# Strassen's identity in the second MLP's down product

**Trace summary.** One profiled execution on the slowest core, in us unless ns is written; L12 is line 12 of the kernel. 1 busy time (PEld: TensorE's weight loads), 2 busy tenths in 40 slices (PEclk: granted clock), 3 DMA queues, 4 the chain that ended last, 5 costly groups with the idle time before them and its releaser, 6 DMA issues.

```text
span 1176.6 us, 16519 instructions
## 1 busy us (share of the span) xinstructions
PE 1158.9 (98%) x6124; PEld 942.9 (80%) x6124; DVE 702.0 (60%) x1078; ACT 478.4 (41%) x858; POOL 24.8 (2%) x23
## 2 busy tenths in 40 slices
PE   7999999999999999999999999999999999999997
PEld 6877776698888888888898886678988888888886
DVE  6786577777877887843886336848633323324335
ACT  7754444555134134234541114835632432422431
POOL 0000000000000000000000004300000000000000
PEclk9999999999999999999999999999999999999999
DMA  9412211237766776734424221222422323323301
GB/s 316 132 52 72 72 50 41 73 121 255 235 230 216 244 236 208 224 108 165 139 76 152 72 72 47 92 90 72 144 90 90 109 88 95 113 81 104 116 12 71
DMA packets 77770, 146.36 MB, mean 124 GB/s; under 512 B 7938, under 2 KB 11906, under 8 KB 77698
## 3 DMA queue, kind: packets, MB, share of 16 engines
q1 hardware_dynamic: 54258, 99.12, 25.5%
q10 hardware_dynamic: 23440, 46.28, 12.2%
HBM read 142.46 MB, written 2.13 MB: 123 GB/s over the span
## 4 chain that ended last, share of the span: by engine, by line
PE 88%; DVE 6%; ACT 3%; issue 2%; DMA 1%; ACTq 0%; DVEq 0%
PE gemm L1119 25%; PE gemm L1120 25%; PE gemm L1121 25%; PE aux L1367 1%; PE gemm L1407 1%; PE aux L1160 1%; PE gemm L1408 1%; PE gemm L1409 1%; PE aux L1647 1%; PE aux L1615 1%; PE gemm L1317 1%; DVE nmax L2232 1%; DVE w_lo L1736 1%; PE aux L1119 1%; DMA x_turned<-in_x_turned 1%
## 5 line engine op out<-in xcount | busy, mean ns | idle before, releaser
L1119 PE MATMUL gemm<-xt_hi,w_hi 128*128 128x512 f32 (+1 forms) x704 | 254.4, 361 | 0.3 <-DVE xt_lo L1726 0.3
L1120 PE MATMUL gemm<-xt_lo,w_hi 128*128 128x512 f32 (+1 forms) x704 | 253.5, 360 | 0.0
L1121 PE MATMUL gemm<-xt_hi,w_lo 128*128 128x512 f32 (+1 forms) x704 | 253.5, 360 | 0.0
L1736 DVE TENSOR_TENSOR w_lo<-w_raw,w_hi 128x1024 fp32r<-128x1024 f32 (+1 forms) x175 | 206.8, 1209 | 35.9 <-ACT w_hi L870 30.0
L870 ACT ACTIVATE w_hi<-w_raw 128x1024 fp32r<-128x1024 f32 x124 | 124.1, 1050 | 211.5 <-PE gemm L1121 135.9
L1119 PE MATMUL gemm<-w_hi,ht_hi 128*128 128x512 f32 (+1 forms) x512 | 198.9, 388 | 0.0
L1121 PE MATMUL gemm<-w_hi,ht_lo 128*128 128x512 f32 (+1 forms) x512 | 198.4, 387 | 0.0
L1120 PE MATMUL gemm<-w_lo,ht_hi 128*128 128x512 f32 (+1 forms) x512 | 198.4, 387 | 0.0
L1119 PEld LDWEIGHTS gemm<-xt_hi,w_hi 128*128 128x128 f32 x704 | 132.7, 189 | 20.8 <-DVE xt_lo L1726 0.5
L1121 PEld LDWEIGHTS gemm<-xt_hi,w_lo 128*128 128x128 f32 x704 | 132.7, 188 | 19.9
L1120 PEld LDWEIGHTS gemm<-xt_lo,w_hi 128*128 128x128 f32 x704 | 132.7, 188 | 19.9
(11 more groups left out here) (262 smaller groups left out, 1388.5 us busy)
## 6 DMA issues: line engine op xcount, KB each, us to landing
wm<-in_w_mod ACTq DMA_DIRECT2D x64, 512.0 KB, 4.7
w_raw<-in_w_up SPq DMA_DIRECT2D x32, 512.0 KB, 4.1
w_raw<-in_w_down SPq DMA_DIRECT2D x32, 512.0 KB, 5.7
w_raw<-in_w_mlp_in SPq DMA_DIRECT2D x32, 512.0 KB, 3.7
w_raw<-in_w_mlp_out SPq DMA_DIRECT2D x32, 512.0 KB, 4.6
w_raw<-in_w_in SPq DMA_DIRECT2D x31, 512.0 KB, 4.6
w_raw<-in_w_out SPq DMA_DIRECT2D x16, 512.0 KB, 3.9
x<-in_x SPq DMA_DIRECT2D x4, 512.0 KB, 5.5
```

What stands on the lines that cost most here:

```text
L1119: pe.matmul(bank, lh, rh, start=(k == 0), stop=False)
L1120: pe.matmul(bank, lh, rl, start=False, stop=False)
L1121: mm = pe.matmul(bank, ll, rh, start=False, stop=(k == KT - 1))
L1736: dve.tensor_tensor(w_lo[slot(s)][:, ks, 0:width], raw[q][:, :, 0:width], w_hi[slot(s)][:, ks, 0:width].bitcast(F32), ALU.subtract).then_i ...
```

**Old kernel.**

- measured time, median of 3: 1178.24 us
- span of the profiled execution: 1176.6 us
- TensorE matmul (PE) busy: 1158.9 us, 98%
- VectorE (DVE) busy: 702.0 us, 60%
- ScalarE (ACT) busy: 478.4 us, 41%
- GpSimd (POOL) busy: 24.8 us, 2%
- PE's part of the chain that ended last: 88%
- HBM traffic, mean over the span: 123 GB/s

**Reference program.**

```python
def _sq_relu_mlp(h, w1, w2):
    return jnp.square(jax.nn.relu(h @ w1)) @ w2

y_x = _sq_relu_mlp(_modulate(x, g_pre_mlp[l], sh2, sc2), w_mlp_in[l], w_mlp_out[l])
x = x + gt2 * _rmsnorm(y_x, g_post_mlp[l])
```

**Modification.** In the first three chunks of this MLP the down product, hidden (512 x 1024) times weights (1024 x 1024), is taken as a 2 x 2 product of blocks by the Winograd form of Strassen's identity: seven block products instead of eight. Each block product is 256 x 512 x 512, so 2 x 4 x 3 = 24 matmuls, as many as a tile of before. Its operands are blocks or sums of blocks: four sums of weight blocks (t1 to t4) and four of hidden blocks (s1 to s4), made in float32 by VectorE and then split as before. Products p1 and p5 stay in PSUM over the three chunks, in the `aux` banks; the other five are added up in SBUF and merged during the last chunk, which takes its down product plainly. The products of a chunk are put between the up tiles, two in the same chunk and five in the next. Hidden activations are kept as float32 (`h2`) and split part by part into two buffers in turn. Up weights come in units of 1024 x 256 columns (two DMAs) into one slot of w_hi and w_lo, whose halves are used in turn; down weights use the halves of the other slot. The loops over chunks are written out.

```diff
...
 
 
+PRODUCTS = ("p1", "p7", "p5", "p6", "p2", "p4", "p3")
+ADDED = ("p7", "p6", "p2", "p4", "p3")
+W_SUMS = ("t1", "t3", "t2", "t4")
+H_SUMS = ("s3", "s1a", "s1b", "s2", "s4")
+FAST = NCH - 1
+
+
+W_HALF = {"p1": 1, "p7": 0, "p5": 0, "p6": 1, "p2": 0, "p4": 1, "p3": 0}
+W_BEFORE = {"p1": (1, "p4"), "p7": (1, "p3"), "p5": (0, "p7"), "p6": (0, "p1"), "p2": (0, "p5"), "p4": (0, "p6"),
+            "p3": (0, "p2")}
+
+
+def product_n(i, p):
+
+    return len(PRODUCTS) * i + PRODUCTS.index(p)
...
+def mlp2_steps():
+
+    out = []
+    for i in range(NCH):
+        for c in range(8):
+            out.append(("up", i, c))
+            if i and c < 4:
+                out += [(p, i - 1, 0) for p in (("p5", "p6"), ("p2",), ("p4",), ("p3",))[c]]
+            if i < FAST and c in (4, 5):
+                out.append(("p1" if c == 4 else "p7", i, 0))
+    return out
+
...
 
+        R = top[0]
         raw = [place(f"w_raw{q}", [P, UK, NC], F32) for q in range(UQ)]
+        raw_u = [at(f"raw_u{v}", [P, 4, 256], F32, R + 4 * K * v) for v in range(2)]
+        raw_z = raw[2:4]
...
+
+        h2 = at("h2", [P, 8, S], F32, H)
+        part_hi = [at(f"part_hi{r}", [P, 4, 256], F32R, H + 16 * K + 8 * K * r) for r in range(2)]
+        part_lo = [at(f"part_lo{r}", [P, 4, 256], F32R, H + 20 * K + 8 * K * r) for r in range(2)]
+        h2_hi = at("h2_hi", [P, 8, S], F32R, H + 16 * K)
+        h2_lo = at("h2_lo", [P, 8, S], F32R, H)
 
         A = region(16)
...
         prob_t = [at(f"prob_t{i}", [P, 4, P], F32, T + 4 * K + 2 * K * i) for i in range(2)]
+        part_sum = at("part_sum", [P, 4, 256], F32, T)
+        sum6 = at("sum6", [P, 2, NC], F32, T + 4 * K)
...
         v_2 = at("v_2", [P, TT, S], F32, E + 8704)
+        raw_x = [at(f"raw_x{v}", [P, UK, NC], F32, E + 4 * K * v) for v in range(2)]
+        raw_y = [at(f"raw_y{v}", [P, UK, NC], F32, E + 8 * K + 4 * K * v) for v in range(2)]
...
@@ -458,6 +547,20 @@
...
+        def part_of(p):
+
+            if p == "p1":
+                return h2[:, 0:4, 0:256]
+            if p in ("p2", "p4"):
+                return h2[:, 4:8, 0:256] if p == "p2" else h2[:, 4:8, 256:S]
+            return part_sum[:]
 
...
@@ -542,7 +645,91 @@
                     sp.wait_ge(bias_added, 2 * (NH // 2 * n + j) + 2)
...
+            def up_half(i, u):
+
+                src = t["w_mlp_in_2"].rearrange("(u k p) n -> u p k n", k=4, p=P)
+                for v in range(2):
+                    if (i, u) == (0, 2):
+                        sp.wait_ge(unit_split, 4 * SLAB_MLP2 + v + 1)
+                    else:
+                        sp.wait_ge(up_lo, up_unit_n(i, u, v) - 2)
+                    c0 = i * D + u * 256
+                    sp.dma_start(raw_u[v][:], src[v, :, :, c0:c0 + 256]).then_inc(up_loaded[v], 16)
...
+            def load_b11(i):
+                for v in range(2):
+                    if i:
+                        sp.wait_ge(down_lo, down_n(i - 1, "p4", v))
+                    else:
+                        sp.wait_ge(gemm_done, TILE_OUT2 + 1)
+                    sp.dma_start(raw_x[v][:], down_quarter(i, 0, 0, v)).then_inc(x_raw[v], 16)
+
+            def load_b12(i):
+                for v in range(2):
+                    if i:
+                        sp.wait_ge(w_summed, w_sum_n(i - 1, "t4", v))
+                        sp.wait_ge(down_lo, down_n(i - 1, "p2", v))
+                    sp.dma_start(raw_y[v][:], down_quarter(i, 0, 1, v)).then_inc(y_raw[v], 16)
+
+            def load_b21(i):
+                for v in range(2):
+                    sp.wait_ge(down_lo, down_n(i, "p7", v))
+                    sp.dma_start(raw_y[v][:], down_quarter(i, 1, 0, v)).then_inc(y_raw[v], 16)
+
+            def load_b22(i):
+                for v in range(2):
+                    if i:
+                        sp.wait_ge(down_lo, down_n(i - 1, "p3", v))
+                    else:
+                        sp.wait_ge(unit_split, 4 * SLAB_MLP2 + 2 + v + 1)
+                    sp.dma_start(raw_z[v][:], down_quarter(i, 1, 1, v)).then_inc(z_raw[v], 16)
...
+            slab(SLAB_MLP2, t["w_mlp_in_2"], 0, NC)
+            up_half(0, 2)
+            load_b22(0)
+            up_half(0, 3)
+            for i in range(NCH):
+                if i:
+                    up_half(i, 1)
+                    up_half(i, 2)
+                    if i < FAST:
+                        load_b12(i)
+                        load_b11(i)
+                    else:
+                        plain_unit(0, 0)
+                        plain_unit(0, 1)
+                    up_half(i, 3)
+                    if i < FAST:
+                        load_b22(i)
+                    else:
+                        plain_unit(0, 2)
+                        plain_unit(0, 3)
+                if i < FAST:
+                    load_b21(i)
+                    up_half(i + 1, 0)
+            for e in range(UQ):
+                plain_unit(1, e)
 
             stored = 0
...
@@ -1084,24 +1271,140 @@
...
+            def up_high(i, u, vs=range(2)):
+
+                for v in vs:
+                    act.wait_ge(up_loaded[v], 16 * (4 * i + u - 1))
+                    act.wait_ge(up_done, 2 * (4 * i + u - 1))
+                    act.activation(w_hi[1][:, 4 * v:4 * v + 4, 256 * (u % 2):256 * (u % 2) + 256], raw_u[v][:],
+                                   ACT.Copy).then_inc(up_hi, 1)
...
+            def down_high(i, p):
+
+                back, before = W_BEFORE[p]
+                for v in range(2):
+                    if p == "p1":
+                        act.wait_ge(x_raw[v], 16 * (i + 1))
+                    elif p == "p2":
+                        act.wait_ge(y_raw[v], 16 * (2 * i + 2))
+                    elif p == "p3":
+                        act.wait_ge(z_raw[v], 16 * (i + 1))
+                    else:
+                        act.wait_ge(w_summed, w_sum_n(i, {"p7": "t3", "p5": "t1", "p6": "t2", "p4": "t4"}[p], v))
+                    if i >= back:
+                        act.wait_ge(down_done, down_n(i - back, before))
+                    else:
+                        act.wait_ge(gemm_done, TILE_MLP2)
+                    src = (raw_z if p == "p3" else raw_y if p in ("p7", "p2") else raw_x)[v]
+                    k = 4 * W_HALF[p] + UK * v
+                    act.activation(w_hi[0][:, k:k + UK, :], src[:], ACT.Copy).then_inc(down_hi, 1)
...
+            def part_high(i, p):
+
+                n = product_n(i, p)
+                if n >= 2:
+                    act.wait_ge(down_done, 2 * (n - 1))
+                if p in ("p1", "p2", "p4"):
+                    act.wait_ge(h2_made, 8 * i + (4 if p == "p1" else 8))
+                else:
+                    act.wait_ge(h_summed, h_sum_n(i, {"p7": "s3", "p5": "s1b", "p6": "s2", "p3": "s4"}[p]))
+                act.activation(part_hi[n % 2][:], part_of(p), ACT.Copy).then_inc(parts_hi, 1)
+
+            def relu_2(i, c):
+
+                n = 8 * i + c + 1
+                act.wait_ge(up_done, n)
+                if i:
+                    act.wait_ge(h_summed, h_sum_n(i - 1, "s2" if c < 4 else "s4"))
+                act.activation(h2[:, c, :], gp[mlp2_bank("up", i, c, 0)][:], ACT.Relu).then_inc(h2_relu, 1)
+                act.wait_ge(h2_relu, n)
+                act.activation(h2[:, c, :], h2[:, c, :], ACT.Square).then_inc(h2_made, 1)
...
+            for i in range(NCH):
+                if i:
+                    relu_2(i - 1, 7)
+                    up_high(i, 1, [0])
+                    part_high(i - 1, "p5")
+                    up_high(i, 1, [1])
+                    part_high(i - 1, "p6")
+                relu_2(i, 0)
+                if i:
+                    down_high(i - 1, "p2")
+                    part_high(i - 1, "p2")
+                    down_high(i - 1, "p4")
+                    part_high(i - 1, "p4")
+                relu_2(i, 1)
+                up_high(i, 2)
+                if i:
+                    down_high(i - 1, "p3")
+                    part_high(i - 1, "p3")
+                relu_2(i, 2)
+                if 0 < i < FAST:
+                    down_high(i, "p1")
+                elif i:
+                    plain_high(0, 0)
+                    plain_high(0, 1)
+                relu_2(i, 3)
+                if i < FAST:
+                    down_high(i, "p7")
+                    part_high(i, "p1")
+                    relu_2(i, 4)
+                    up_high(i, 3)
+                    part_high(i, "p7")
+                    relu_2(i, 5)
+                    up_high(i + 1, 0)
+                    down_high(i, "p5")
+                    relu_2(i, 6)
+                    down_high(i, "p6")
+                else:
+                    up_high(i, 3)
+                    plain_high(0, 2)
+                    plain_high(0, 3)
+                    act.wait_ge(down_lo, down_n(FAST - 1, "p4"))
+                    load(fin_gate[:], mod(0, 5), fin_loaded)
+                    load(fin_gain[:], spread(t["g_post_mlp"]), fin_loaded)
```

(339 more changed lines are left out.)

23 lines of the change are left out of this document (14 added, 9 removed).

**Estimate beforehand.** TensorE was taken to bound the kernel where the change acts. From 1178.2 us, minus 16.3 for matmuls left out, plus 1.3 of stalls, came 1163.2 us, range 1161.4 to 1167.5.

**After the run.** The kernel now needs 1.3% less time.

| | before | after |
|---|---|---|
| measured time, median (runs) | 1178.55 us (4) | 1162.63 us (4) |
| ratio after/before, 95% interval | | 0.9866 [0.9854, 0.9877] |
| span of the profiled execution | 1176.6 us | 1160.7 us |
| matmuls in the trace | 6124 | 6050 |
| PE busy | 1158.9 us | 1142.1 us |

A forecast was written before the change was run, and what follows sets the result against it.

The forecast's parts named there:

- 16.3 us removed: Changed chunks of this MLP: 24 matmuls fewer in each of three chunks, 3 x 5.44 = 16.3 us, all on the path.
- 1.3 us of new waits: Stalls of TensorE at p5 and p1: 0 to 0.5 us each, about 1 to 1.5 us in all; 1.3 in the sum.
- VectorE's work in a middle period: Per changed chunk, 41 passes at 1.22 us and 10 PSUM additions at 0.69 us: 57 us of 81.6, against 30 before.
- ScalarE's at 40: Per changed chunk, about 29 x 1.05 + 16 x 0.6 = 40 us on ScalarE, which does not fill the chunk.
- the tightest places: Products p5, one tile after the last hidden tile, and p1: stalls of 0 to 0.5 us expected at each.
- 4.9 was forecast: At p5: first reader 0.20, relu and square 1.2, weight copy 1.05, two low parts 1.22 each; some 4.9 us of 5.44.
- p1's chain: Begun at p3's end: two weight copies, a part's copy and the part's low part, close to 5.4 us.
- The rival, VectorE's list falling behind: VectorE's in-order list lags; each of 21 products waits 1 us for its low part: 1183 us; chance of slower 0.03.

**Why the prediction was right.**

**What was forecast.** 1163.2 us, from 16.3 us removed and 1.3 us of new waits; 1162.6 us was measured. The stage was taken to be bound by TensorE alone, so that each matmul left out is worth its full pitch.

**The main cause of the 15.9 us.** Seven block products in place of eight leave out 24 matmuls in each of three chunks, 72 x 0.2267 = 16.3 us, and the one new wait gives 0.7 us of it back. The trace shows it as a period of 81.60 us in place of 87.0, with TensorE busy throughout at full clock. With the 24 matmuls of one product issued twice in each chunk, and everything else left changed, the kernel took 1179.1 us beside 1178.4 us of the kernel before (ratio 1.0006 [0.9997, 1.0016]): the gain is gone, to within the 0.7 us that the new wait costs.

**VectorE's added work lies beside TensorE.** VectorE's work in a middle period was forecast at 57 us of 81.6 and came out at 54.2, ScalarE's at 40 and came out at 38. With the weight sums cut to 16 of 512 columns VectorE worked 24.7 us less and the kernel took 1163.0 us, no less than with them.

**The waits were mis-sized, and all but one misplaced.** The forecast named products p5 and p1 as the tightest places, with 0 to 0.5 us of waiting at each in every chunk, 1 to 1.5 us in all. They are the tightest, but five of these six places had no wait. In the trace p5 has a margin of 0.64 us (its hidden part is ready 4.80 us after the last up tile that it needs, where 4.9 was forecast), and p1 of the second and third chunks one of 0.59 us. The forecast had p1's chain "close to 5.4 us"; it took 4.85 us from the end of p3 (925.20 to 930.05). The terms that it listed for this chain (three copies at 1.05 and one low part at 1.22, with 0.20 for the first reader) make only 4.6 us, and it left out that VectorE makes the low parts of two pieces of p7's weights (2.36 us) before p1's. The only new wait, 0.62 us, stands at p1 of the first chunk, which the forecast did not look at apart from the later ones: there the last up tile that p1 needs ends just one tile ahead of it (in later chunks product p3 lies between), so relu and square of that tile join the chain; and p1's part stands on ScalarE and VectorE behind the splits of p7's weights, which p1 does not need. This wait cost 0.7 us, with the slower start of the matmuls behind it. With 0.7 us in place of 1.3 the sum would have been 1162.6 us, as measured. That the term for waits came so near is in part luck: the delay that it stood for came from a chain that it did not describe. Putting p1's part ahead of p7's splits wasn't tried.

**The rival, VectorE's list falling behind.** As the strongest way to end slower the forecast named a wait of 1 us for the low part at each of the 21 products, 1183 us in all. This did not happen: 20 of the 21 started on time. Its price, one microsecond for each microsecond of wait, nearly holds for the wait of 0.62 us, which cost 0.74; for waits of 2.0 and 4.9 us it is too low, and no run has one of 1 us. With two more VectorE passes in front of p5 in three chunks, the kernel took 1173.2 us: 6.1 us of waits and 3.5 us or more of slower matmuls. With p5 issued ahead of the up tile that covers it, the kernel took 1184.6 us, slower than before the change: 14.8 us of waits and 7.15 us of matmuls at the lower clock. So the saving of 16.3 us rests on the tiles between the products, and by a small margin: three places with waits of 5 us take all of it back.

**What to carry to other kernels.**

Where TensorE is busy for the whole of a stage at full clock, a change that takes matmuls away is worth their count times their pitch, whatever it adds to engines that have room (here 24.6 us a chunk on VectorE), as long as each new dependent chain (here relu, square, the sum and the two-step split of the hidden part, with a split of up weights between them in the lists: 4.8 us) has a full tile of other matmuls (5.44 us) in front of its reader. Check that margin at each boundary, the first chunk by itself, since its tiles differ. Price a wait of TensorE like those of 2.0 and 4.9 us here above its length, for the clock may go with it.

**What the runs showed that was not expected.**

The granted clock halved after quite short waits. A wait of 4.9 us took it from 1.00 to 0.50 each of three times, and each of the products behind needed 2.3 to 2.5 us more. A wait of 2.0 us did so at two of three places (5.53, 7.17 and 7.16 us for equal work), and the fall came about 1 us after the matmuls had started again. The wait of 0.6 us in the kernel after left it at 1.00. The Trainium skill, TensorE: Matmul & The Clock Gate, section "Why this matters for your kernels", warns that gaps between bursts of matmuls bring the lower clock back. The three falls at waits of 4.9 us agree with it. The two behind waits of 2.0 us came with gaps shorter than those it warns of; there the measurement decides.

The up weights now come in rows of 256 columns in place of 512, and the page of the profile counts 26242 packets under 2 KB where it had 11906; yet a load of 512 KB took 3.9 us to land (median), against 3.7 us before, and the first reader, ScalarE's copy of these weights, never sat idle for them (0.0 us before L1280).
